# Bias tables read backwards, float32 values in the second attention, norm factors spread by copy and transposes

## The chip, the core and the metric

The kernel runs on one core of one Trainium2 chip. The metric is the time of one execution in device microseconds. Five engines work at once and meet in semaphores: TensorE (PE), VectorE (DVE), ScalarE (ACT), GpSimd (POOL) and SyncE (SP), which issues the DMAs.

## The reference

Two transformer blocks on x of 1024 tokens by 1024 channels, in float32. The first has a gated short convolution beside an attention with 8 heads, shared keys and values of 64 channels, a learned index that picks 256 keys per query, and a bias by distance; then a gated feed-forward. The second has a pooling mixer and then a sliding-window attention with 16 heads in two groups of 8, each group with its own keys and values:

```python
s = einsum('bqhgd,bkhd->bhgqk', qn, kn) + pos_bias      # 128 queries, 256 keys: own block and the one before
s = where(mask, s, NEG_INF)                              # key in (t - 128, t]
m = maximum(max(s, axis=-1), sink)
p = exp(s - m) / (sum(exp(s - m)) + exp(sink - m))
o = einsum('bhgqk,bkhd->bqhgd', p, vn)
y = (o * silu(z)) @ w_out
```

`pos_bias` depends on the distance of query and key alone (32 buckets, one number per bucket and head). Between the parts stand RMS norms: `x * rsqrt(mean(x * x) + eps) * g`, the mean over channels.

## The kernel before, in words

Activations lie with channels on the partitions and tokens along the columns. Every large product is made of float32 parts split in two: `hi` is the value rounded to fp32r, `lo` the rest, and a product is three fp32r products, hi·hi, hi·lo and lo·hi. A plain float32 product is one call too, but the trace has two PE records for it.

The order of the work is written out by hand for each engine: one method per engine and stage (`pe_keys`, `act_keys`, ...), run one after the other. Inside the attentions `pipeline(n, stages)` (line 107) gives each engine its order: at step s it calls each (lag, function) with item s - lag. Engines run their own list in order and wait for named events. The recorded line of nearly all instructions is that of the wrapper that issues them (L67 matmul, L70 transpose, L73 activation, L76 tensor_tensor, L79 scalar_tensor_tensor, L85 tensor_copy, L103 tensor_tensor_reduce, L109 DMA), so the tile names tell them apart.

**Bias tables.** 24 rows of 384 numbers, one row per head, lie in DRAM by falling distance (`constants`, line 3716). `sp_table` (1650) loads for each of 128 queries a row of 256 that starts one number later than the last query's, for 8 heads at once: T1 for the first attention, T2 (two tiles) for the second. The load puts query p where query 127 - p belongs. `pe_flip` (1635) mirrors the 128 partitions by float32 products with a reversed identity, two wide PSUM tiles per table, four products of 512 columns; `act_flip` (1644) copies them back over the table. The first table's flip stands in `pe_qkv` between two projections; the others stand in `pe_keys` (2994) before projections 6 and 8 of 16. Behind it DVE (`dve_qkv`) or POOL (`affine_select` in `pool_attend`, `pool_keys`) finish and mask the table.

**Second attention** (`*_window`, 3303 to 3479). 32 items: 8 pairs of heads j by 4 pairs of token blocks m. For each item:
- PE: scores for both heads in the two row halves of the array (`pe_score2`), one step ahead.
- DVE: `top`, lag 0: four fused operations, score plus table and running maximum (128 columns in place of 256 for two of them when m = 0). ACT: `exps`, lag 0, four exponentials with their sums. POOL: `sink` lag 0 and `total` lag 1, two small additions. DVE: `norm` lag 2, a reciprocal. POOL: `norm` lag 2, 1024 columns times that.
- PE: `turned`, lag 3, eight transposes into two PSUM halves (a ring of three). ACT copies each half to `pt2` as fp32r (p2h), and DVE subtracts (`turned_low`, p2l).
- PE: `values`, lag 4. V stands transposed in `vc`, as hi and lo, each block with 64 columns of zeros beside it, so that a 128-column slice puts a head's output in the upper or lower half of the partitions. Per head and key block three products; blocks 2m (256 columns), 2m + 1 and 2m - 1 (128 each; the last is missing at m = 0).
- Every second item, at lag 5, the finished PSUM tile `o2` (one half, no ring) is multiplied on DVE with z (`stored`), split by ACT (o2h) and, as the last thing of POOL's step, POOL (o2l, `stored_low`). z lies in one single tile, `zs`; SP loads the next one when o2l is done (`sp_z2`, 3348).

After the last item SP, ACT, DVE wait for `WINDOWED` (3483) and the output projection begins.

**Norms.** The sums over channels give, per token on a partition, a factor r. It has to stand along the columns on all partitions. `dve_sums` (827), `dve_diag2` (984) and `dve_start` (1319) make four diagonal 128x128 tiles, identity times r; one float32 product of 512 columns with a tile of ones (`pe_rstd` 842, `pe_rstd2` 991, `pe_r1` 1001) spreads them. There are ten such products.

Of the kernel before, what the change touches and what calls it, by code (L numbers as in the profile page):

```python
# [7 lines left out]
F32 = mybir.dt.float32  # L8
FR = mybir.dt.float32r
# [135 lines left out]
class Net:  # L145
# [36 lines left out]
    def setup(self):  # L182
# [20 lines left out]
        self.flip = small("flip", 128)  # L203
# [69 lines left out]
        self.vc = m("v2c", 12, FR, cols=4096)  # L273
        self.vend = self.sb("v2e", 51, 192, FR, 2048)
        self.nsk = self.sb("nsk", 51, 16, F32, 2816)
        self.T2 = [m(f"t2{i}", 24 + 2 * i, cols=2048) for i in range(2)]
        self.pt2 = [(m(f"p2h{i}", 16 + i, FR), m(f"p2l{i}", 18 + i, FR)) for i in range(2)]
# [523 lines left out]
    def dve_sums(self, e, nm, h, diagonal=True):  # L801
# [175 lines left out]
    def dve_diag2(self, e, nm, h, k):  # L977
# [6 lines left out]
        e.tensor_tensor(nm.dg[h if k else 2 + h].rearrange("p (t c) -> p t c", t=4),  # L984
                        self.ident[:, :].unsqueeze(1).to_broadcast([128, 4, 128]),
                        r[:, 4 * k:4 * k + 4].unsqueeze(2).to_broadcast([128, 4, 128]), ALU.mult).then_inc(
            self.sig["vec"].up(("diag", nm.name, h, k)), 1)

    def pe_rstd2(self, e, nm, h):
        e.wait_ge(*self.at("diag", nm.name, h, 1))  # L990
        e.matmul(self.ps2(nm, h), self.ones[:, :], nm.dg[h], start=True, stop=True).then_inc(
            self.sig["prod"].up(("prod", "rstd", nm.name, h, 1)), 1)

    def pe_r1(self, e, nm):
# [4 lines left out]
        for h in range(2):  # L999
            e.wait_ge(*self.at("diag", nm.name, h, 0))  # L1000
            e.matmul(self.halves[2 * i + h].ap, self.ones[:, :], nm.dg[2 + h], start=True, stop=True).then_inc(
# [174 lines left out]
    def sp_start(self, e):  # L1176
# [8 lines left out]
        e.dma_start(self.flip[:, :], C["flip"]).then_inc(c.up(("c", 0)), 16)  # L1185
# [109 lines left out]
    def dve_start(self, e):  # L1295
# [16 lines left out]
        def rest(h):  # L1312
# [6 lines left out]
            e.tensor_tensor(nm.dg[0].rearrange("p (t c) -> p t c", t=4),  # L1319
                            self.ident[:, :].unsqueeze(1).to_broadcast([128, 4, 128]),  # L1320
                            r.unsqueeze(2).to_broadcast([128, 4, 128]), ALU.mult).then_inc(
# [313 lines left out]
    def pe_flip(self, e, name, T):  # L1635
        for i in range(2):
            p = self.take(e, (name, i))
            e.wait_ge(*self.at("loaded", name))
            for h in range(2):
                c = i * 1024 + h * 512  # L1640
                ins = e.matmul(p[:, h * 512:h * 512 + 512], self.flip[:, :], T[:, c:c + 512], start=True, stop=True)
            ins.then_inc(self.sig["prod"].up(("prod", (name, i))), 1)

    def act_flip(self, e, name, T):
        for i in range(2):
            e.wait_ge(*self.at("prod", (name, i)))
            e.activation(T[:, i * 1024:i * 1024 + 1024], self.ps((name, i)), ACT.Copy).then_inc(
                self.sig["evac"].up(("flipped", name, i), ("free", (name, i))), 1)
# [21 lines left out]
    def act_qkv(self, e):  # L1670
# [6 lines left out]
        for j in range(3):  # L1677
# [6 lines left out]
            if j == 1:  # L1684
                self.act_flip(e, "t1", self.T1)

    def dve_qkv(self, e):
        for hd in range(8):
            t = self.T1[:, hd * 256:hd * 256 + 256]
            e.wait_ge(*self.at("flipped", "t1", hd // 4))  # L1690
            e.tensor_scalar(t, t, self.T1[:, hd * 256:hd * 256 + 1], 8.0, ALU.subtract, ALU.mult).then_inc(
# [2057 lines left out]
```

## Time and profile before

| | |
|---|---|
| median of 3 runs | 2551.67 us (2547.03 to 2552.69) |
| the profiled execution | 2549.82 us, span 2548.0 us |
| PE busy | 2456.4 us, 96% |
| DVE, ACT, POOL busy | 65%, 37%, 24% |
| granted PE clock, mean | 0.988 |
| second attention | about 2307 to 2442 us of the span |

The span runs from the first instruction to the last; the time of the execution has 1.8 us around it. A clock of 1.00 is the full one. Durations are those of single instructions and overlap, since engines take the next one before the last has ended; start-to-start differences are what a further instruction costs.

### The profile page before, as it was taken

What the parts mean: (1) busy time and instruction counts of PE and PEld (TensorE: products, weight loads), DVE (VectorE), ACT (ScalarE), POOL (GpSimd) and SP (SyncE); (2) the same over time, 40 slices, a digit from 0 to 9 for tenths busy, and PEclk for the clock granted to TensorE, in tenths of its full rate; (3) what the DMA queues carried; (4) which work ended last, traced back from release to release, by engine and by line L of the source; (5) the groups of instructions that cost most, each with busy time, mean ns of one, the idle gap of its engine ahead of it and who ended that gap; (6) DMA issues with size and microseconds to landing.
All of it is one profiled execution on the core that took longest, in us unless ns stands there. A gap on an engine that the chain in (4) does not pass through costs nothing.

```text
span 2548.0 us, 32240 instructions
## 1 busy us (share of the span) xinstructions
PE 2456.4 (96%) x12320; PEld 2023.0 (79%) x12320; DVE 1650.6 (65%) x2768; ACT 940.0 (37%) x1837; POOL 620.3 (24%) x516
## 2 busy tenths in 40 slices
PE   7899999998998999999999999999999999999998
PEld 5688888787876788888888877888877787788987
DVE  4599999476327888887644368476586565105833
ACT  5521211485224333333311243233234146226842
POOL 3157422464442000000000220000000045235753
PEclk9999999999999999999999999999999999999999
DMA  5112233202353556653623132332346124542252
GB/s 191 34 42 67 88 95 100 58 2 100 132 186 104 156 182 193 197 181 108 239 83 116 66 99 83 100 99 83 116 165 244 62 66 149 169 133 97 91 166 99
DMA packets 264323, 302.10 MB, mean 119 GB/s; under 512 B 11272, under 2 KB 216556, under 8 KB 264172
## 3 DMA queue, kind: packets, MB, share of 16 engines
q1 hardware_dynamic: 263860, 299.96, 36.0%
q8 instruction: 99, 1.62, 0.3%
q14 instruction: 52, 0.43, 0.1%
q10 hardware_dynamic: 312, 0.09, 0.0%
HBM read 228.15 MB, written 70.29 MB: 117 GB/s over the span
## 4 chain that ended last, share of the span: by engine, by line
PE 65%; DVE 6%; ACT 2%; DMA 1%; issue 1%; POOL 0%; SPq 0%; DVEq 0%; ACTq 0%
PE ps L67 63%; PE ps L70 2%; DVE tmp L76 1%; DVE pwa L76 1%; DVE tmp L79 1%; DVE B2l L76 1%; DMA raw<-in_w_out 1%; DVE wl L76 0%; DVE X L79 0%; DMA raw<-in_w_ffn_gate 0%; ACT wh L73 0%; DVE pwb L76 0%; ACT tmp L73 0%; DVE XO L79 0%; DVE ws L76 0%
## 5 line engine op out<-in xcount | busy, mean ns | idle before, releaser
L76 POOL TENSOR_TENSOR wl<-raw,wh 128x512 fp32r<-128x512 f32 (+1 forms) x224 | 294.2, 1334 | 1563.5 <-ACT wh L73 1563.5
L73 ACT ACTIVATE wh<-raw 128x512 fp32r<-128x512 f32 (+1 forms) x388 | 226.4, 621 | 239.5 <-PE ps L67 176.2
L67 PE MATMUL ps<-B2h,wh 128*128 128x512 f32 x616 | 243.6, 395 | 10.5 <-DVE tmp L76 9.4
L67 PE MATMUL ps<-B2h,wl 128*128 128x512 f32 x616 | 241.4, 392 | 0.0
L67 PE MATMUL ps<-B2l,wh 128*128 128x512 f32 x616 | 241.1, 391 | 0.0
L73 ACT ACTIVATE tmp<-ps 128x512 f32<-128x512 f32 (+5 forms) x161 | 117.2, 738 | 296.9 <-PE ps L67 284.8
L73 ACT ACTIVATE wh<-ws 128x512 fp32r<-128x512 f32 x152 | 94.4, 626 | 294.7 <-DVE ws L76 267.2
L67 PE MATMUL ps<-ah,wh 128*128 128x512 f32 (+1 forms) x608 | 192.6, 393 | 8.6 <-DVE al L76 4.4
L76 DVE TENSOR_TENSOR tmp<-tmp,ps 128x512 f32<-128x512 f32 x204 | 138.5, 684 | 89.9 <-PE ps L67 70.3
L67 PE MATMUL ps<-B3h,wh 128*128 128x512 f32 x448 | 179.6, 401 | 15.0 <-DVE B3l L76 7.6
L67 PE MATMUL ps<-ah,wl 128*128 128x512 f32 (+1 forms) x608 | 190.4, 390 | 0.0
L67 PE MATMUL ps<-al,wh 128*128 128x512 f32 (+1 forms) x608 | 190.4, 390 | 0.0
L67 PE MATMUL ps<-B3l,wh 128*128 128x512 f32 x448 | 176.9, 395 | 0.0
L67 PE MATMUL ps<-B3h,wl 128*128 128x512 f32 x448 | 176.9, 395 | 0.0
L100 DVE MATCH_REPLACE8 sm<-m,sm 128x384 f32<-128x384 f32 (+2 forms) x192 | 167.2, 880 | 0.0
L97 DVE MAX8 m<-sm 128x8 f32<-128x384 f32 (+2 forms) x192 | 161.4, 884 | 0.0
L67 PEld LDWEIGHTS ps<-B2h,wh 128*128 128x128 f32 x616 | 116.6, 189 | 36.1 <-DVE tmp L76 10.6
L76 DVE TENSOR_TENSOR X<-X,ps 128x1024 f32<-128x1024 f32 (+1 forms) x56 | 59.5, 1067 | 131.0 <-PE ps L67 131.0
L67 PEld LDWEIGHTS ps<-ah,wh 128*128 128x128 f32 (+1 forms) x608 | 113.3, 187 | 35.9 <-issue 10.1
L67 PEld LDWEIGHTS ps<-B2h,wl 128*128 128x128 f32 x616 | 116.3, 189 | 24.6
L67 PEld LDWEIGHTS ps<-B2l,wh 128*128 128x128 f32 x616 | 116.6, 189 | 24.0 <-issue 0.2
L67 PEld LDWEIGHTS ps<-ah,wl 128*128 128x128 f32 (+1 forms) x608 | 113.6, 187 | 24.7 <-issue 0.2
(296 smaller groups left out, 5554.7 us busy)
## 6 DMA issues: line engine op xcount, KB each, us to landing
ada<-in_ada_w SPq DMA_DIRECT2D x48, 512.0 KB, 3.6
raw<-in_w_in SPq DMA_DIRECT2D x37, 512.0 KB, 4.3
raw<-in_a_w_in SPq DMA_DIRECT2D x33, 512.0 KB, 4.3
gates<-tmp SPq DMA_DIRECT2D x32, 512.0 KB, 3.0
raw<-in_w_ffn_gate SPq DMA_DIRECT2D x24, 512.0 KB, 5.0
hd<-tmp SPq DMA_DIRECT2D x22, 512.0 KB, 4.1
gf<-hd SPq DMA_DIRECT2D x22, 512.0 KB, 6.8
raw<-in_a_w_out SPq DMA_DIRECT2D x20, 512.0 KB, 3.4
```

The source lines that it names most:

```text
L67: return self.e.matmul(*a, **k) if self.e else Ins()
L70: return self.e.transpose(*a, **k) if self.e else Ins()
L73: return self.e.activation(*a, **k) if self.e else Ins()
L76: return self.e.tensor_tensor(*a, **k) if self.e else Ins()
L79: return self.e.scalar_tensor_tensor(*a, **k) if self.e else Ins()
L97: return self.e.max(*a, **k) if self.e else Ins()
L100: return self.e.match_replace(*a, **k) if self.e else Ins()
```

## The change

- The table in DRAM stands by rising distance. The load then puts each query on its own partition, with the keys in reverse; tables are read through `keys`, a slice with step -1, by DVE (`top`, `top_near`) and POOL (`near`). The mirror products, their copies and the tile `flip` go. Masks and subtraction wait for the load.
- V of the second attention is one float32 tile `V2` without zeros. The transposed shares are copied once, as float32, to four tiles `ptw`: the first head's half by ACT in even items and by DVE in odd ones, the second's by DVE always. The values are one float32 product per head and key block, 64 columns of V, into the upper or lower 64 partitions.
- The norm factors are copied along 128 columns each (one-input copy with a repeated operand), and four transposes take the place of the product with ones.

```diff
-            e.tensor_tensor(nm.dg[i % len(nm.dg)].rearrange("p (t c) -> p t c", t=4),
-                            self.ident[:, :].unsqueeze(1).to_broadcast([128, 4, 128]),
-                            r[:, 4 * k:4 * k + 4].unsqueeze(2).to_broadcast([128, 4, 128]), ALU.mult).then_inc(
+            e.tensor_copy(nm.dg[i % len(nm.dg)].rearrange("p (t c) -> p t c", t=4),
+                          r[:, 4 * k:4 * k + 4].unsqueeze(2).to_broadcast([128, 4, 128])).then_inc(
...
+    def pe_spread(self, e, p, wide):
+        for i in range(4):
+            c = slice(i * 128, i * 128 + 128)
+            ins = e.transpose(p[:, c], wide[:, c], self.ident[:, :])
+        return ins
...
-            e.matmul(p[:, k * 512:k * 512 + 512], self.ones[:, :], nm.dg[i % len(nm.dg)], start=True, stop=True).then_inc(
+            self.pe_spread(e, p[:, k * 512:k * 512 + 512], nm.dg[i % len(nm.dg)]).then_inc(
...
-            if j == 1:
-                self.pe_flip(e, "t1", self.T1)
...
+    def keys(self, T, hd, first, end=256):
+
+        return T[:, hd * 256 + 256 - end:hd * 256 + 256 - first][:, ::-1]
...
-            for odd in (0, 1):
-                e.wait_ge(*self.at("p2lo", n, odd))
-                for blk, c0, c1, p0 in ((2 * m, 0, 256, 128), (2 * m + 1, 128, 256, 384), (2 * m - 1, 0, 128, 0)):
-                    if blk < 0:
-                        continue
-                    V, pc = [self.v2(j // 4, low, blk, odd) for low in (0, 1)], slice(odd * 512 + p0, odd * 512 + p0 + c1 - c0)
-                    ins = self.prods(e, po[:, c + c0:c + c1], V, (PH[:, pc], PL[:, pc]),
-                                     m % 2 == 0 and odd == 0 and blk == 2 * m, m % 2 == 1 and odd == 1 and blk == 2 * m - 1)
+            for blk, c0, c1, p0 in ((2 * m, 0, 256, 128), (2 * m + 1, 128, 256, 384), (2 * m - 1, 0, 128, 0)):
+                if blk < 0:
+                    continue
+                for odd, r in ((0, slice(0, 64)), (1, slice(64, 128))):
+                    e.wait_ge(*self.at("p2t", n, odd))
+                    k = odd * 512 + p0
+                    ins = e.matmul(po[r, c + c0:c + c1], self.V2[:, v + blk * 64:v + blk * 64 + 64], P[:, k:k + c1 - c0],
+                                   start=m % 2 == 0 and blk == 2 * m, stop=m % 2 == 1 and blk == 2 * m - 1)
...
+    def turned2(self, e, n, odd, signal):
+        c = slice(odd * 512, odd * 512 + 512)
+        e.wait_ge(*(self.at("pv2", n - 4) if n >= 4 else self.at(*self.QZ)))
+        e.wait_ge(*self.at("prod", ("p2", n, odd)))
+        to, src = self.PT2[n % 4][:, c], self.ps(("p2", n, odd))
+        ins = e.tensor_copy(to, src) if signal is self.sig["vec"] else e.activation(to, src, ACT.Copy)
+        ins.then_inc(signal.up(("p2t", n, odd), ("free", ("p2", n, odd))), 1)
...
         def turned(n):
-            e.wait_ge(*(self.at("pv2", n - 2) if n >= 2 else self.at(*self.QZ)))
-            for odd in (0, 1):
-                e.wait_ge(*self.at("prod", ("p2", n, odd)))
-                e.activation(self.pt2[n % 2][0][:, odd * 512:odd * 512 + 512], self.ps(("p2", n, odd)), ACT.Copy).then_inc(
-                    self.sig["ahi"].up(("p2hi", n, odd)), 1)
+            if n % 2 == 0:
+                self.turned2(e, n, 0, self.sig["evac"])
...
-                    self.T2[j // 4][:, t + o:t + 256], -1.0, self.nsk[:, 2 * j + odd:2 * j + odd + 1], ALU.add, ALU.min,
+                    self.keys(self.T2[j // 4], (2 * j + odd) % 8, o), -1.0, self.nsk[:, 2 * j + odd:2 * j + odd + 1], ALU.add, ALU.min,
...
+        def turned(n):
+            if n % 2:
+                self.turned2(e, n, 0, vec)
+            self.turned2(e, n, 1, vec)
...
-    dist = np.maximum(255 - np.arange(384), 0)
+    dist = np.maximum(np.arange(384) - 127, 0)
```

## Rows read from the trace of the kernel before

**Rows 1.** the page, part 4: the chain that ended last, by engine, share of the span.

```profile
PE 65%; DVE 6%; ACT 2%; DMA 1%; issue 1%; POOL 0%; SPq 0%; DVEq 0%; ACTq 0%
```

**Rows 2.** stretch, us, busy PE, PEld, DVE, ACT, POOL, granted clock, DMA share, GB/s.

```profile
540.00:560.00 20.00, 19.94 (x229) 16.91 (x225) 13.97 (x52) 16.76 (x37) 12.13 (x17) 1.00 0.01 2
...
2320.00:2340.00 20.00, 17.72 (x165) 16.41 (x161) 15.95 (x63) 17.10 (x58) 12.32 (x16) 0.91 0.27 90
...
2360.00:2380.00 20.00, 20.00 (x200) 18.84 (x197) 17.18 (x63) 17.84 (x66) 16.05 (x19) 1.00 0.25 93
```

**Rows 3.** the chain in order of time: start us, us, what; second attention.

```profile
2345.65 1.02 PE ps L70 x8
2346.67 2.90 PE ps L67 x26
...
2358.45 2.23 PE ps L67 x24
```

**Rows 4.** PE's timeline, second attention: start us, us, instruction.

```profile
2373.24 0.36 PE L67 MATMUL ps<-p2h,v2c 128*128 128x256 f32 x1
...
2374.74 0.39 PE L67 MATMUL ps<-k2h,q2h 64*128 64x256 f32 x2
...
2375.64 1.09 PE L70 MATMUL ps<-ident,tmp 128*128 128x128 f32 x8
2376.49 0.36 PE L67 MATMUL ps<-p2h,v2c 128*128 128x256 f32 x1
...
2378.67 0.39 PE L67 MATMUL ps<-k2h,q2h 64*128 64x256 f32 x2
```

**Rows 5.** PE's timeline, values and transposes of the first attention.

```profile
601.96 1.97 PE L67 MATMUL ps<-pt,vf 128*64 128x128 f32 x32 [0.26 <-ACT pt L73]
603.86 1.09 PE L70 MATMUL ps<-ident,tmp 128*128 128x128 f32 x8
```

**Rows 6.** DVE's timeline, start and end of the second attention.

```profile
2333.74 0.69 DVE L76 TENSOR_TENSOR zs<-zs,ps 128x512 f32<-128x512 f32 x1 [0.44 <-PE ps L67]
...
2423.99 0.69 DVE L76 TENSOR_TENSOR zs<-zs,ps 128x512 f32<-128x512 f32 x1 [0.41 <-DMA zs<-qd]
2424.59 0.48 DVE L103 CUSTOM_DVE_ANT_0 tmp<-ps,t,nsk 128x256 f32<-128x256 f32 x1
...
2426.21 1.29 DVE L76 TENSOR_TENSOR p2l<-ps,p2h 128x512 fp32r<-128x512 f32 x2
2427.41 0.17 DVE L88 RECIPROCAL st<-st 128x4 f32<-128x4 f32 x1
...
2437.63 0.69 DVE L76 TENSOR_TENSOR zs<-zs,ps 128x512 f32<-128x512 f32 x1 [1.52 <-DMA zs<-qd]
...
2443.31 0.69 DVE L76 TENSOR_TENSOR zs<-zs,ps 128x512 f32<-128x512 f32 x1 [3.79 <-DMA zs<-qd]
```

**Rows 7.** POOL's timeline, second attention: sink, total, low part of an output.

```profile
2426.38 0.20 POOL L76 TENSOR_TENSOR st<-st,sk 128x4 f32<-128x4 f32 x1 [0.82 <-DVE st L103]
2426.53 0.20 POOL L76 TENSOR_TENSOR st<-st 128x4 f32<-128x4 f32 x1
2427.11 1.28 POOL L76 TENSOR_TENSOR o2l<-zs,o2h 128x512 fp32r<-128x512 f32 x1 [0.38 <-ACT o2h L73]
```

**Rows 8.** the tile zs: its sixteen loads.

```profile
DMA to landing us min/median/max: 2.6/2.7/4.2
```

**Rows 9.** PE's timeline at the first table's mirror products.

```profile
467.89 3.59 PE L67 MATMUL ps<-t,flip 128*128 128x512 f32 x8
470.92 1.03 PE L67 MATMUL ps<-ah,wh 128*128 128x512 f32 x2
```

**Rows 10.** products with ones, DVE's diagonal, DVE's copies (ns min/median/max; us busy, mean ns).

```profile
L67 PE MATMUL ps<-tmp,ones x16: 590/591/1219, 12.6 to 2115.0; 128*128 128x512 f32 x16
...
L76 DVE TENSOR_TENSOR tmp<-ident,r 128x512 f32<-128x512 f32 x8 | 6.3, 795 | 0.3
...
L85 DVE COPY pt<-ps x48: 281/490/692, 498.2 to 605.0; 128x128 f32<-128x128 f32 x12, 128x256 f32<-128x256 f32 x12, 128x384 f32<-128x384 f32 x12, 128x512 f32<-128x512 f32 x12
```

More of the change, by code:

```diff
@@ L272, in setup @@
         self.K2 = [(m(f"k2h{i}", 8 + 2 * i, FR), m(f"k2l{i}", 9 + 2 * i, FR)) for i in range(2)]
-        self.vc = m("v2c", 12, FR, cols=4096)
-        self.vend = self.sb("v2e", 51, 192, FR, 2048)
+        self.V2 = m("v2f", 12)
         self.nsk = self.sb("nsk", 51, 16, F32, 2816)
         self.T2 = [m(f"t2{i}", 24 + 2 * i, cols=2048) for i in range(2)]
-        self.pt2 = [(m(f"p2h{i}", 16 + i, FR), m(f"p2l{i}", 18 + i, FR)) for i in range(2)]
+        self.PT2 = [m(f"ptw{i}", 16 + i) for i in range(4)]
         self.qb = [(m(f"q2h{i}", 20 + i, FR), m(f"q2l{i}", 22 + i, FR)) for i in range(2)]
@@ L990, in pe_rstd2 @@
         e.wait_ge(*self.at("diag", nm.name, h, 1))
-        e.matmul(self.ps2(nm, h), self.ones[:, :], nm.dg[h], start=True, stop=True).then_inc(
+        self.pe_spread(e, self.ps2(nm, h), nm.dg[h]).then_inc(
             self.sig["prod"].up(("prod", "rstd", nm.name, h, 1)), 1)
@@ L1000, in pe_r1 @@
             e.wait_ge(*self.at("diag", nm.name, h, 0))
-            e.matmul(self.halves[2 * i + h].ap, self.ones[:, :], nm.dg[2 + h], start=True, stop=True).then_inc(
+            self.pe_spread(e, self.halves[2 * i + h].ap, nm.dg[2 + h]).then_inc(
                 self.sig["prod"].up(("prod", "rstd", nm.name, h, 0)), 1)
@@ L1631, in pe_qkv @@
             self.gemm(e, ("q", j), self.unit(("q", j), self.w8(W, C_Q + 128 * j)), h)
-            if j == 1:
-                self.pe_flip(e, "t1", self.T1)
[L1635 to L1648, printed above, removed]
+    def keys(self, T, hd, first, end=256):
+        return T[:, hd * 256 + 256 - end:hd * 256 + 256 - first][:, ::-1]
     def sp_table(self, e, name, T, h0):
@@ L1930, in top_near @@
                     e.wait_ge(*self.at("lfree", n - 7))
-                near = self.T1[:, hd * 256 + 256 - s1:hd * 256 + 256]
+                near = self.keys(self.T1, hd, 256 - s1)
             e.tensor_tensor_reduce(L[:, s0:s1], self.ps(key)[:, 0:s1 - s0], near, -0.125, mf if b > 1 else 3.0e38,
@@ L1948, in pool_attend @@
     def pool_attend(self, e):
-        t1 = self.T1[:, :].rearrange("p (h c) -> p h c", h=8)[:, :, 128:256]
+        t1 = self.T1[:, :].rearrange("p (h c) -> p h c", h=8)[:, :, 0:128]
         e.wait_ge(*self.at("t1", 7))
-        e.affine_select(out=t1, in_=t1, compare_op=ALU.is_ge, fill=NEG, base=0, pattern=[[0, 8], [-1, 128]],
+        e.affine_select(out=t1, in_=t1, compare_op=ALU.is_ge, fill=NEG, base=-127, pattern=[[0, 8], [1, 128]],
                         channel_multiplier=1).then_inc(self.sig["gps"].up(("t1c",)), 1)
@@ L3130, in act_keys @@
             if j == 12:
-                e.wait_ge(*self.at("zv2"))
                 e.wait_ge(*self.at("prod", "v2t"))
-                for kv in (0, 1):
-                    for hi, of in self.v2_blocks(kv, 0):
-                        e.activation(hi, of(self.ps("v2t")), ACT.Copy).then_inc(self.sig["ahi"].up(("v2hi", kv)), 1)
+                e.activation(self.V2[:, :].rearrange("p (k i c) -> p k i c", k=2, c=64),
+                             self.ps("v2t")[:, :].rearrange("p (i k c) -> p k i c", k=2, c=64), ACT.Copy).then_inc(
+                    self.sig["evac"].up(("v2",), ("free", "v2t")), 1)
             if j >= 2:
@@ L3159, in dve_keys2 @@
                         ALU.subtract).then_inc(self.sig["vlo"].up(("k2lo", kv)), 1)
-    def v2(self, kv, low, blk, odd):
-        m = 16 * kv + 8 * low + blk
-        if m == 31:
-            return self.vend[:, 64 - 64 * odd:192 - 64 * odd]
-        return self.vc[:, 128 * m + 64 - 64 * odd:128 * m + 192 - 64 * odd]
-    def v2_parts(self, kv):
-        rows = lambda p: p.rearrange("p (i c) -> p i c", c=128)
-        c, n = 2048 * kv, 7 if kv else 8
-        yield rows(self.vc[:, c:c + 128 * n])[:, :, 64:128], None
-        if kv:
-            yield self.vc[:, c + 960:c + 1024], None
-    def v2_blocks(self, kv, low):
-        c = 2048 * kv + 1024 * low
-        n = 7 if kv and low else 8
-        rows = lambda p: p.rearrange("p (i c) -> p i c", c=128)
-        yield rows(self.vc[:, c:c + 128 * n])[:, :, 64:128], lambda p: rows(p[:, 0:128 * n])[:, :, 64 * kv:64 * kv + 64]
-        if n == 7:
-            yield self.vend[:, 64:128], lambda p: p[:, 896 + 64 * kv:960 + 64 * kv]
     def dve_keys(self, e):
@@ L3722, in constants @@
     invc = np.stack([w / np.minimum(t + 1, w) for w in (2, 4, 8, 16)]).astype(np.float32).reshape(1, 64)
-    return {"ident": np.eye(128, dtype=np.float32), "flip": np.eye(128, dtype=np.float32)[::-1].copy(), "oneh": oneh, "invc": invc}
+    return {"ident": np.eye(128, dtype=np.float32), "oneh": oneh, "invc": invc}
 _INS = ["x", "g_mix", "w_in", "b_gate", "conv_w", "w_branch_a", "w_branch_b", "w_out", "rel_bias", "g_ffn",
```

60 lines of the change are left out of this document (15 added, 45 removed).

## The prediction

> **What bounds the kernel now.** I read the page first: the chain that ended last lies on TensorE (PE) for 65% of the span, on VectorE (DVE) for 6% [rows 1]. That is an average; the busy time by stretches says where another engine is close. A change of one stage must be priced in that stage, so I went to the second attention (2307 to 2442 us). There PE shows 20.00 us of 20 while DVE, ScalarE (ACT) and GpSimd (POOL) show 17.18, 17.84 and 16.05 [rows 2]: PE sets the pace, but three engines stand right behind it. The chain of waits agrees: over four items it is only PE, 15.03 us from transposes to transposes (2345.65 to 2358.45 + 2.23) [rows 3], so 7.5 us for two items. The question is what is late next once PE has less to do.
>
> **The change, part by part.**
>
> *Values of the second attention (PE).* An item with three key blocks per head has 18 fp32r products of 128x128 weights now. They take from 2376.49 to the next scores at 2378.67, 2.18 us; with two blocks (m = 0) 2373.24 to 2374.74, 1.50 us [rows 4]. After it they are plain float32 with 64 columns of V, the two heads in the two column halves of the array. The first attention has exactly this form with 128 moving columns: 32 instruction records (a float32 product is two) in 603.86 - 601.96 = 1.90 us, that is 0.059 us a record and 0.24 us for a pair of heads and one block [rows 5]. With 256 columns I take twice the streaming, 0.45 us. So an item costs 2 x 0.24 + 0.45 = 0.93 us, m = 0 0.69 us: 1.25 and 0.81 us less, 24 x 1.25 + 8 x 0.81 = 36 us of PE. Of this only what the next bound leaves is gained.
>
> *What is late next.* DVE per two items now: the product with z 0.60 (start to start), two times four maxima of 1.62, two reciprocals of 0.08, and four subtractions, 1.20 a pair, 2426.21 to 2427.41 [rows 6]. The four subtractions become three copies; the first attention copies the same shape in 692 ns, against about 685 here, so each stands for 0.6 [rows 10]. DVE: 0.6 + 3.24 + 0.16 + 1.8, 5.8 to 6.0 us of two items. ACT loses three of four copies of 0.5 us, falling to about 5.3; PE comes to 7.5 - 2.3 = 5.2. None of them is the new bound, I think. It is a loop round one buffer, zs: product with z on DVE (0.60), maxima of the item behind it, until POOL's sum of the sink starts (2426.38 - 2424.59 = 1.79), that and the total on POOL (2 x 0.15), the low part of the output (1.28) [rows 6, 7], the DMA of the next z, median 2.7 us to landing [rows 8], some 0.06 of semaphores. Sum 6.73 us; where the item behind has m = 0, two of its maxima are of 128 columns and it is 0.27 less. POOL does one such store in two items and reaches it only behind the sink, so the loop can't be cut shorter. Before the change it had 0.8 us of air. Thirteen rounds, seven at 6.73 and six at 6.46, are 85.9 us; the fourteenth has no maxima in it and I take 5.7, as between the last two (2443.31 - 2437.63) [rows 6]. The first product with z, now at 2333.74, comes 0.81 + 1.25 = 2.1 us earlier, at 2331.7. The fifteenth is then at 2331.7 + 91.6 = 2423.3, against 2437.63: 14.3 us. Behind it PE has two items of values, 2 x 1.25 = 2.5 us less. The stage gives **17 us**. New is that PE's values wait for a copy that stands behind the four maxima on DVE, with the next scores queued behind them on PE; the copy is made a step (3 us) ahead of them and has four tiles in place of two, so I cost it at nothing. Without that step of air it would be the 1.2 us of two copies per two items. Ends: 22 + 2.5 + 2 if DVE's 5.9 us were the pace, and 7 if the loop and the in-order queues between them cost another 0.7 us a round.
>
> *Mirror products gone (PE).* The first table's four are 3.59 us in one row, and the following product is slowed until about 471.3: 3.4 us of PE's path [rows 9]. The second's two pairs are sixteen records at that pace, 6.9 us, where PE is busy throughout. Together **10.3 us**. ACT's six copies of 1 us and the wait on them lay beside PE. The table's loads stay where they were on SP's queue, and mask and subtraction wait for the load instead, so nothing gets later. If the start of the first attention takes its time from another chain, the first 3.4 are lost: 6.9 is the lower end.
>
> *Norms' factors.* Ten times a float32 product of 512 columns (two records, 0.43 us apart, 590 ns long) becomes four transposes at the 0.107 us that eight in 0.85 us show ahead of the values [rows 10, 4]: 0.43 us less each, twice that at the start where the records take up to 1219 ns. DVE's diagonal, 795 ns in the mean, becomes a copy without a second tensor. No row has it: above, it is the 692 ns of a copy from PSUM; below, the 281 ns that the shortest copies take, at 128 columns [rows 10]. I take 0.5, half-way, which matters in three places where DVE is the one waited for. 10 x 0.43 + 0.8 + 3 x 0.25 = 5.9, of which I count **5**, with 1 and 7 as the ends, since some products lie in PE's pauses.
>
> *Reversed tables.* Every maximum of the second attention and 48 additions on POOL in the first now read one operand backwards. No row shows such a read. I take the forward price, because the streams stay one element a step; a gain is excluded, since the operations are bounded by their other operand too. As the other bound I take half the rate: copies of 128 and 512 columns take 281 and 692 ns [rows 10], 1.07 ns a column, so 0.27 us more for each 256-column maximum. Weighed among the rivals.
>
> *V, its zeros, the mirror's load.* ACT's and DVE's splits and POOL's memsets run while PE does its long products; nothing waits for them at the end. Zero.
>
> Sum: 17 + 10.3 + 5 = 32.3 us off the profiled execution's 2549.82 us. Fresh runs have their median at 2551.67, 1.9 above it, so I put 2551.67 - 32.3 = **2519 us**.
>
> **The rivals.**
>
> *PE keeps the pace.* If two column halves with 256 moving columns don't overlap, or each change between row halves, full array and column halves costs more than the 0.1 to 0.2 us that the first attention shows, an item's values take near 1.9 us and the stage saves 24 x 0.3 = 7 us: 2551.67 - 7 - 15.3 = 2529. The overlap of 128-column pairs speaks against it.
>
> *Backward reads are slow.* Eight maxima of 0.27 us more per two items: DVE 5.9 + 2.2 = 8.1, above today's 7.5; the stage then costs 15 x 0.6 = 9 us, less 4.5 at its ends. With the 15.3 elsewhere 2541. POOL's additions in the first attention have air (12.13 us of 20 busy in 540 to 560 [rows 2]).
>
> *DVE rather than the loop.* Should landing or sink come sooner than I reckon, the pace is 5.9: 2510.
>
> *Elsewhere is hidden.* The stage gives 17, but the first attention and the norms give back most: 17 + 6.9 + 1 = 25, 2527.
>
> *PE's clock falls, and it gets slower.* In the second attention PE would be at work 5.2 of 6.6 us. Where it waited some 2 us in a row, in 2320 to 2340, the granted clock is 0.91, that is, part of the stretch at the lower level of 1.2 GHz; in 2360 to 2380 it is 1.00, the 2.4 GHz level [rows 2]. At the lower level all through, PE needs 10.4 us for two items, 2.9 more than today: 15 x 2.9 = 43 us, less the 15.3 elsewhere, 2579. It decides from a mean clock below about 0.6 in this stage. The first attention has the same three kinds of products, DVE and ACT waits between them, and clock 1.00 in 540 to 560 [rows 2], so I give it little. The Trainium skill (TensorE: Matmul & The Clock Gate, Part 4: PE-mode transpose) says that transposes don't count as busy for the clock in the same way; the change raises their share, and by that rule it would be this rival. The 540 to 560 stretch has such transposes in every item and doesn't bear it out.
>
> The Trainium skill (TensorEngine Tiling (Array Packing), Key Properties) has it that a change of the tiling mode drains the engine; the change adds one per item, and if a drain were a whole instruction's length it would be the first rival. No row here separates that.
>
> **How the numbers follow.** Forecast 0.62, PE keeps the pace 0.07, slow backward reads 0.08, DVE the pace 0.08, elsewhere hidden 0.11, clock falls 0.04. The range 2508 to 2538 takes in the four nearer cases and the ends of the terms (24.5 + 10.3 + 7 above, 7 + 6.9 + 1 below); backward reads in part and the clock stay outside. A measurement of this kernel can tell 0.2%, 5 us, from no change. Only the clock, and backward reads at more than I reckon, reach no change or worse: faster 0.94, same 0.02, slower 0.04.
>
> **What the profile after would show.** Products with z 6.4 to 6.9 us apart, each right behind a landing of zs, and PE with pauses of half a microsecond per item; 0.93 us from first values to next scores; maxima still 0.48 us and POOL's additions as long as before; the clock 1.00 in the stage; no gap where the mirror products were. I am wrong if the rounds are 7.2 us or more, if DVE shows no idle time ahead of the product with z, or if the stage's gain turns up again as a wait in the last projection.

## The result and the profile after

The changed kernel takes 2525.49 us (median of four runs, 2521.16 to 2526.76) against 2551.43 us before: 0.9898 of it, with a 95% interval of 0.9881 to 0.9916. That is 26 us less; the forecast was 32.3 less and the range 2508 to 2538 holds it. A second set of runs gave 2526.05 us and 0.9900 (0.9884 to 0.9917). The profiled execution has a span of 2524.9 us, 23.1 less than the one of before.

The page, part 1 (first line) and part 4, by engine and by line, answers to [rows 1]:

```profile
PE 2420.2 (96%) x12140; PEld 1982.2 (79%) x12140; DVE 1638.4 (65%) x2749; ACT 913.3 (36%) x1782; POOL 617.6 (24%) x514
...
PE 62%; DVE 8%; DMA 2%; POOL 2%; ACT 1%; issue 1%; SPq 0%; DVEq 0%; ACTq 0%
PE ps L67 61%; DMA zs<-qd 1%; PE ps L70 1%; DVE tmp L76 1%; DVE tmp L103 1%; POOL o2l L76 1%; DVE pwa L76 1%; DVE B2l L76 1%; DVE wl L76 1%; DVE tmp L79 1%; DMA raw<-in_w_ffn_gate 0%; DVE X L79 0%; DVE pwb L76 0%; DVE zs L76 0%; DVE XO L79 0%
```

TensorE's share of the chain fell from 65% to 62%; DMA rose from 1% to 2% and POOL from 0% to 2%, and the load of zs and its low part o2l now have rows of their own. The stretches, columns as in [rows 2]:

```profile
540.00:560.00 20.00, 19.93 (x223) 16.80 (x222) 14.29 (x50) 16.39 (x37) 11.12 (x16) 1.00 0.01 2
2320.00:2340.00 20.00, 18.44 (x197) 14.20 (x197) 17.27 (x65) 16.68 (x62) 15.62 (x19) 1.00 0.24 81
2360.00:2380.00 20.00, 17.35 (x186) 13.32 (x185) 17.05 (x64) 15.94 (x59) 16.34 (x21) 1.00 0.28 93
```

In 2360 to 2380 PE fell from 20.00 to 17.35 us of 20, and no other engine went up to fill the stretch. Four engines between 16 and 17.4 of 20 at the full granted clock are the sign of a loop: something is waited for that is no engine's work. The chain in order of time shows it (start us, us, what), one round:

```profile
2376.52 0.69 DVE zs L76
...
2378.90 0.35 POOL st L76 x2
2379.25 1.25 POOL o2l L76
2380.51 3.24 DMA zs<-qd
2383.78 0.69 DVE zs L76
```

Between the first line and POOL's stand four maxima of 0.40 us each. Product with z, maxima, the sums on POOL, the subtraction, the load of the next z, product with z: 7.26 us here, and no piece of PE in it. Before, the same stretch was PE alone [rows 3]. The tile zs, over its sixteen rounds (count: ns min/median/max; the third line is what DVE's product waited for, us and times; the last is its load):

```profile
L76 DVE TENSOR_TENSOR zs<-zs,ps x16: 687/687/691, 2321.4 to 2421.3; 128x512 f32<-128x512 f32 x16
...
L76 POOL TENSOR_TENSOR o2l<-zs,o2h x16: 1270/1284/1292, 2324.1 to 2422.7; 128x512 fp32r<-128x512 f32 x16
...
  DMA zs<-qd: 11.9, 13
...
DMA to landing us min/median/max: 2.6/2.8/4.3
```

DVE waited for the landing in thirteen rounds, where it had been seven. The fourteen rounds counted below run from the first product with z to the fifteenth; they last 6.75 us in the mean, but 7.2 to 7.3 us where the load took 3.2 us, the first, third, fifth, seventh and ninth. PE's timeline of one item, which answers to [rows 4]:

```profile
2351.28 0.33 PE L67 MATMUL ps<-k2h,q2h 64*128 64x128 f32 x2 [0.58 <-DVE st L103]
...
2352.17 1.09 PE L70 MATMUL ps<-ident,tmp 128*128 128x128 f32 x8
2353.19 1.09 PE L67 MATMUL ps<-ptw,v2f 128*64 128x256 f32 x12
2354.21 0.39 PE L67 MATMUL ps<-k2h,q2h 64*128 64x256 f32 x2
```

The values take 1.02 us (2353.19 to 2354.21) where they took 2.18. DVE's groups (us busy, mean ns | idle before):

```profile
L103 DVE CUSTOM_DVE_ANT_0 tmp<-ps,t,nsk 128x256 f32<-128x256 f32 x112 | 47.9, 477 | 8.5 <-PE ps L67 7.9 <-DMA qd<-tmp 0.6
...
L85 DVE COPY ptw<-ps 128x512 f32<-128x512 f32 x48 | 31.6, 685 | 2.2 <-PE ps L70 2.1
...
L85 DVE COPY tmp<-r 128x512 f32<-128x512 f32 x8 | 4.2, 531 | 0.3
```

### The profile page after: what moved, and what is told of

Same layout as the page of the kernel before. It is cut to its first block, busy times and chain, and to the rows that moved or that the text cites. A ratio compares the mean times of both kernels' runs of the same rounds, so it can differ in the third digit from the quotient of the medians.

```text
span 2524.9 us, 31761 instructions
## 1 busy us (share of the span) xinstructions
PE 2420.2 (96%) x12140; PEld 1982.2 (79%) x12140; DVE 1638.4 (65%) x2749; ACT 913.3 (36%) x1782; POOL 617.6 (24%) x514
## 4 chain that ended last, share of the span: by engine, by line
PE 62%; DVE 8%; DMA 2%; POOL 2%; ACT 1%; issue 1%; SPq 0%; DVEq 0%; ACTq 0%
PE ps L67 61%; DMA zs<-qd 1%; PE ps L70 1%; DVE tmp L76 1%; DVE tmp L103 1%; POOL o2l L76 1%; DVE pwa L76 1%; DVE B2l L76 1%; DVE wl L76 1%; DVE tmp L79 1%; DMA raw<-in_w_ffn_gate 0%; DVE X L79 0%; DVE pwb L76 0%; DVE zs L76 0%; DVE XO L79 0%
## 5 line engine op out<-in xcount | busy, mean ns | idle before, releaser
L67 PE MATMUL ps<-B2h,wh 128*128 128x512 f32 x616 | 243.5, 395 | 10.7 <-DVE tmp L76 9.6
L67 PEld LDWEIGHTS ps<-B2h,wh 128*128 128x128 f32 x616 | 116.5, 189 | 36.1 <-DVE tmp L76 10.8
```

Source lines behind the costliest of these rows:

```text
L67: return self.e.matmul(*a, **k) if self.e else Ins()
```

## Where the 23 us of the profile lie

All from timelines of the two profiled executions:

| stretch | before | after | gained |
|---|---|---|---|
| first maximum of the second attention to first product with z | 26.44 | 24.91 | 1.5 |
| fourteen rounds, to the fifteenth product with z | 103.89 | 94.44 | 9.45 |
| from there to the first product of the last projection | 4.90 | 2.95 | 1.95 |
| start of the kernel to first maximum of the second attention | 2307.31 | 2296.51 | 10.8 |
| last projection to the end | 105.48 | 106.14 | -0.7 |

The stage gave 12.9 us, everything else 10.1.

## Experiments

**Each part alone.** Three kernels: the kernel before with one of the three parts of the diff each, in short:

```
# norms
-            e.matmul(p[:, k * 512:k * 512 + 512], self.ones[:, :], nm.dg[i % len(nm.dg)], start=True, stop=True).then_inc(
+            self.pe_spread(e, p[:, k * 512:k * 512 + 512], nm.dg[i % len(nm.dg)]).then_inc(
# tables
-                self.pe_flip(e, "t1", self.T1)
...
-                near = self.T1[:, hd * 256 + 256 - s1:hd * 256 + 256]
+                near = self.keys(self.T1, hd, 256 - s1)
# values
-                    ins = self.prods(e, po[:, c + c0:c + c1], V, (PH[:, pc], PL[:, pc]),
...
+                    ins = e.matmul(po[r, c + c0:c + c1], self.V2[:, v + blk * 64:v + blk * 64 + 64], P[:, k:k + c1 - c0],
```

> The kernel before with the norms' part alone (copy and four transposes in place of the product and the product with ones); tables and values as before. My forecast gave this part 5 us of gain, summed from the products' and transposes' own durations; the trace of the changed kernel suggests that less than 2 us of it arrives, since what each norm gains is given back at the next wait for VectorE, for a load or for the clock. Theory: 2547 to 2551 us, ratio 0.998 to 1.000, with the sixteen norms each 0.3 us shorter in the trace. Rival (the norms are on the path to their full sum): 2545 to 2547 us. Rival (the transposes cost more than the product with ones saved): over 2553 us.

> The kernel before with the tables' part alone (no mirror products, no copies of them, reads backwards); norms and values as before. Theory: the mirror products of the first table give 3.4 us and those of the second 6.7 us at the place, some 1 us of it is given back in the first attention; the second attention runs at the pace of before (7.2 to 7.8 us from one product with z to the next), since maxima that read backwards cost the same: 2541 to 2543 us, ratio 0.996 to 0.997. Rival (backward reads are dear somewhere): the rounds of the second attention grow over 7.8 us and the sum is 2546 us or more. Rival (the mirrors were hidden beside other work): 2549 us or more.

> The kernel before with the values' part alone (float32 values in two halves of the array's columns, four places for the turned shares); tables and norms as before. Theory: the whole gain is in the stage of the second attention: it starts 1 to 2 us earlier, its fourteen rounds take 94 to 95 us instead of 103.9 and its tail is 2 us shorter: 2536 to 2539 us, ratio 0.994 to 0.996, and the rounds are those of the changed kernel (6.5 us and 7.2 us in turn), bound by the one tile for z and not by TensorE. Rival (the three parts help one another): less than 9 us alone, and rounds longer than in the changed kernel.

| part alone | median us | ratio to before | 95% interval | forecast | worth |
|---|---|---|---|---|---|
| norms | 2546.76 | 0.9987 | 0.9979 to 0.9996 | 5 | 3.3 |
| tables | 2540.14 | 0.9958 | 0.9945 to 0.9970 | 10.3 | 10.7 |
| values | 2537.40 | 0.9952 | 0.9938 to 0.9966 | 17 | 12.2 |

The last column is 2550.19 us, the median of before beside them, times one minus the ratio. The three add up to 26.2 us, the whole change measured 26: within their intervals, 3 to 4 us to either side for the tables and the values each, the parts don't help or hinder one another. The values came out as expected. The tables gave all of their 10.3 us; the 1 us that was expected to be given back was not. The norms' median lies in the range of the rival that grants them their full sum (2545 to 2547 us) and their ratio in that of the theory, so this run doesn't decide between the two. With the values alone the fourteen rounds take 94.1 us (94.4 in the changed kernel), with the tables alone 103.95 (103.9 before). So the loop belongs to the values' part, and reading the tables backwards costs the rounds nothing.

**The changed kernel without the norms' part, beside the changed kernel again.** Edit of the first, in each place of the norms:

```
-            self.pe_spread(e, p[:, k * 512:k * 512 + 512], nm.dg[i % len(nm.dg)]).then_inc(
+            e.matmul(p[:, k * 512:k * 512 + 512], self.ones[:, :], nm.dg[i % len(nm.dg)], start=True, stop=True).then_inc(
```

> The changed kernel without the norms' part: tables and values as changed, the products and the products with ones of before. The forecast gave the norms 5 us; norms alone measured 0.9987 [0.9979, 0.9996] of before, 3.4 us. Theory (some 3 us of the 5.5 us that the norms' instructions save are on TensorE's path): 2527 to 2530 us, 2 to 5 us over the changed kernel. Rival (the norms give their whole sum): 2530 to 2532 us. Rival (nothing of it is on the path): 2524 to 2527 us, no more than the changed kernel.

> The changed kernel once more, beside the one without norms and on the same chip, so that the two are compared directly and a second profile of it shows what differs from one execution to the next: 2522 to 2528 us; the rounds of the second attention as before within 0.1 us each. The low-clock stretches (495 to 510 us and those of the middle stages) may stand elsewhere or be missing, and the landmarks between 500 and 2300 us with them by up to 4 us; the rival reading, that the change itself brings the low clock at the start of the first attention (0.80 and 0.86 in two stretches of 10 us against 1.00 and 0.83 before), expects it at the same place and size again.

Without the norms' part 2527.45 us, 0.9909 (0.9894 to 0.9924); with it 2526.05, 0.9900 (0.9884 to 0.9917). Here the part is worth 1.4 us, less than the 2 that the theory asked for, and the intervals overlap; alone it was worth 3.3 with an interval of 1 to 5.4. I take 1 to 4 from both together, less than the 5 forecast; the interval of the part alone doesn't exclude 5. The profile without the norms' part also had a shorter second attention, and not by its edit: of the five loads of z that have the queries' loads right behind them two landed after 2.7 us, where all five took more than 3.0 us in both profiles of the changed kernel. Its fourteen rounds took 92.72 us against 94.44 and 94.72. Up to the first maximum of that stage the norms are worth 1.1 and 2.1 us in these profiles. PE's timeline of the first norm shows one place where the gain gets lost. Before:

```profile
12.63 2.07 PE L67 MATMUL ps<-tmp,ones 128*128 128x512 f32 x2
14.49 1.48 PE L70 MATMUL ps<-ident,xn 128*128 128x128 f32 x8
18.22 0.42 PE L67 MATMUL ps<-ah,wh 128*72 128x512 f32 x1 [2.25 <-DVE al L76]
```

After:

```profile
12.40 1.11 PE L70 MATMUL ps<-ident,tmp 128*128 128x128 f32 x4
13.31 1.73 PE L70 MATMUL ps<-ident,xn 128*128 128x128 f32 x8
18.11 0.65 PE L67 MATMUL ps<-ah,wh 128*72 128x512 f32 x1 [3.07 <-DVE al L76]
```

From the spread to the transposes behind it were 1.86 us and are 0.91. But the first product of the index stage starts at 18.11 against 18.22: its wait for DVE's al grew from 2.25 to 3.07 us. The forecast counted 0.8 us for this place. It also shows another way in which gain can be lost: the product that starts at 18.11 takes 0.65 us against 0.42 for the same shape, and the granted clock over 18 to 20 us is 0.53 against 0.70, part of the stretch at the lower level behind that wait.

On the clock the second profile agrees with the rival reading. At the start of the first attention PE is busy 7.84 to 7.85 of 10 us in 490 to 500, and the granted clock, here in the changed kernel's first profile in 490 to 500 and 500 to 510, is low behind that pause:

```profile
490.00:500.00 10.00, 7.85 (x49) 5.18 (x47) 4.31 (x18) 5.69 (x20) 3.57 (x3) 0.80 0.01 2
500.00:510.00 10.00, 9.88 (x95) 7.40 (x91) 5.89 (x28) 7.41 (x27) 7.48 (x10) 0.86 0.00 0
```

The second has 0.87 and 0.79, the kernel before 1.00 and 0.83. But it isn't there every time. The kernel with the values head by head (below) has the changed kernel's instructions up to the second attention, and shows

```profile
490.00:500.00 10.00, 7.84 (x64) 5.47 (x64) 5.22 (x22) 7.15 (x26) 4.19 (x4) 1.00 0.01 2
500.00:510.00 10.00, 9.88 (x109) 7.51 (x111) 7.02 (x35) 8.09 (x28) 8.62 (x12) 1.00 0.00 1
```

So the same instructions run with and without the low stretch, and the first attention from the start of its first product with values to the end of its last takes 111.4 us with it and 108.5 without; 109.9 before. Of the twelve profiles of this study ten have a granted clock under 1.00 somewhere in 490 to 510 us and two have not, this one and that of the tables alone. Whether the change makes the low stretch likelier or longer, these few profiles can't tell. In the comparison of the two profiles it took back 1.5 of the 4 us that the changed kernel had gained by the start of that stage. Between the two profiles of the changed kernel the same instructions of VectorE start up to 3.5 us later in the second at one place (719 us) and 1.0 us earlier at another (from 2020 us), while the spans differ by 0.8. A difference of a few microseconds between two profiles in those stages is therefore no sign of an edit; the sizes of the parts come from the timed runs.

**A second tile for z.** The smaller values leave three tiles free. z is loaded two rounds ahead into two tiles in turn:

```
         self.zs = self.sb("zs", 51, 512)
+        self.zz = [self.zs, m("zsb", 13, cols=512)]
...
-        e.wait_ge(*(self.at("z2lo", m - 1) if m else self.at("prod", "v2")))
+        e.wait_ge(*(self.at("z2lo", m - 2) if m > 1 else self.at("prod", "v2")))
...
-                self.sp_z2(e, n // 2 + 1)
+                self.sp_z2(e, n // 2 + 2)
```

The product, the copy and the subtraction use zz of the pair's parity, and each tile has its own load semaphore.

> The changed kernel with a second tile for z (one of the three that the smaller values freed), so that z is loaded two rounds ahead. Theory (the loop product with z, copy to o2h, subtraction to o2l, load of z sets the pace of the second attention): products with z no longer stand right behind the landing of z; the rounds fall from a mean of 6.74 us to the pace of the next bound, VectorE's 5.9 to 6.3 us in each pair of items, so the stage is 6 to 11 us shorter: 2514 to 2520 us, and 0.985 to 0.988 of the kernel before. Rival (TensorE sets the pace): the rounds stay within 0.15 us of what they are, 2524 to 2527 us, and z is there long before its product. Rival (GpSimd sets it, with two subtractions, divisions and sums in each round): rounds of 6.4 to 6.7 us, 2521 to 2525 us.

2512.12 us (2511.31 to 2515.44), 0.9852 (0.9839 to 0.9866) of the kernel before: the fastest kernel of the study, 13 us under the changed one by the medians and 12 by the ratios. The fourteen rounds take 84.3 us, 6.02 in the mean. DVE's timeline has three products with z, none behind a landing:

```profile
2340.11 0.67 DVE L76 TENSOR_TENSOR zs<-zs,ps 128x512 f32<-128x512 f32 x1
...
2346.69 0.69 DVE L76 TENSOR_TENSOR zsb<-zsb,ps 128x512 f32<-128x512 f32 x1 [0.25 <-PE ps L67]
...
2352.68 0.67 DVE L76 TENSOR_TENSOR zs<-zs,ps 128x512 f32<-128x512 f32 x1
```

The stretches and, for 2349 to 2362 us, the chain by line:

```profile
2320.00:2340.00 20.00, 19.46 (x212) 15.19 (x210) 18.49 (x72) 18.02 (x68) 18.70 (x24) 1.00 0.47 158
2340.00:2360.00 20.00, 18.95 (x202) 14.75 (x202) 18.59 (x71) 17.09 (x64) 17.84 (x22) 1.00 0.34 115
2360.00:2380.00 20.00, 18.93 (x204) 14.75 (x206) 18.86 (x74) 17.59 (x66) 18.41 (x25) 1.00 0.36 126
```

```profile
by line: POOL tmp L76 43.1%; POOL o2l L76 28.5%; POOL st L76 13.0%; DVE tmp L103 12.2%; DVE zs L76 5.2%; issue 2.2%; DVE st L88 1.7%; DVE st L103 0.3%
```

All four engines rose to between 17 and 19.5 of 20 us. Theory holds: the loop set the pace. Without it the rounds come to what DVE alone was reckoned to need, 5.8 to 6.0, but that DVE is the next bound isn't shown by that: the chain has 85% POOL in it, which was not expected.

**The queries' loads behind z's landing.** In the changed kernel every second round of the first ten is 7.2 us, where the forecast has 6.73, and its z lands after 3.2 us, not 2.75. SP issues the next queries' loads right behind that z:

```profile
2353.29 0.38 SPq L109 DMA_DIRECT2D q2h<-qd  x1
```

The edit lets them wait until it has landed:

```
                 e.wait_ge(*self.at("prod", ("s2", 4 * j - 5)))
+                if j > 2:
+                    e.wait_ge(*self.at("zs", 2 * j - 5))
                 self.sp_queries(e, j)
```

> The changed kernel; the loads of the queries for the head pairs 3 to 7 are issued only once the z tile issued just ahead of them has landed. In the changed kernel the z loads with these two loads right behind them land after 3.2 us, the others after 2.7 to 2.8 us, and the rounds with a late z last 7.2 us against 6.5 us. Theory (the landing is a term of the round, one for one): those landings fall to 2.8 us, and the rounds that held them fall by 0.4 to 0.5 us each, some 2 us in all over five rounds. Rival (the longer rounds are long because of the shorter maxima and products at the edge of a head pair, not because of the load): the landings fall and the rounds stay in turn at 6.5 and 7.2 us.

DVE's timeline:

```profile
2337.51 0.69 DVE L76 TENSOR_TENSOR zs<-zs,ps 128x512 f32<-128x512 f32 x1 [0.32 <-DMA zs<-qd]
...
2344.05 0.69 DVE L76 TENSOR_TENSOR zs<-zs,ps 128x512 f32<-128x512 f32 x1 [0.46 <-DMA zs<-qd]
...
2350.85 0.69 DVE L76 TENSOR_TENSOR zs<-zs,ps 128x512 f32<-128x512 f32 x1 [0.46 <-DMA zs<-qd]
...
2357.29 0.69 DVE L76 TENSOR_TENSOR zs<-zs,ps 128x512 f32<-128x512 f32 x1 [0.36 <-DMA zs<-qd]
```

Rounds of 6.54, 6.80 and 6.44 us; each z lands after 2.6 to 2.8 us. The fourteen rounds take 91.59 us against 94.44, and 91.6 was the forecast's sum. The landing enters the round one for one: the five landings fell by 2.57 us in all, and their five rounds by 2.56; the other 0.3 us come from the other nine rounds. That the sum meets the forecast's to 0.1 us is luck, since two profiles of the changed kernel differ by 0.3 in it. The single execution took 2520.84 us, which fits, but proves nothing by itself.

**The values head by head.** In the changed kernel neighbouring products go to different column halves. Here all of one head come first:

```
-            for blk, c0, c1, p0 in (...):
-                for odd, r in ((0, slice(0, 64)), (1, slice(64, 128))):
+            for odd, r in ((0, slice(0, 64)), (1, slice(64, 128))):
+                for blk, c0, c1, p0 in (...):
```

> The changed kernel with the values' products in another order: all of one head (one half of the array's columns), then all of the other, so that neighbours no longer lie in different halves. In the changed kernel the twelve records of an item take 1.02 us, the halves in turn. Theory (the halves run beside each other, and TensorE has 2.5 to 3 us of air in a 20 us stretch): the twelve records take 1.3 to 2.0 us, and since the loop through the z tile sets the pace the rounds grow by less than that, 0 to 0.6 us of the 0.6 to 2.0 us added. Rival (TensorE keeps the pace): rounds longer by the whole of what is added, 0.6 us or more. Rival (the halves do not overlap at all): the twelve records still take 1.02 us and nothing changes.

> The kernel with two z tiles (rounds of 6.0 us, TensorE busy 18.9 of 20 us, GpSimd 18.4) with the values' products head by head. Theory (with the loop gone the engines are nearly level, so TensorE's added time is on the path): rounds longer by most of what the products add, 0.5 to 1.5 us each, 2518 to 2530 us. Rival (the halves do not overlap): 2512 us as with two z tiles. Rival (GpSimd alone sets the pace and covers it): rounds of 6.0 to 6.2 us, under 2515 us.

PE's timeline with one z tile, head by head:

```profile
2356.19 1.57 PE L67 MATMUL ps<-ptw,v2f 128*64 128x256 f32 x12
2357.69 0.39 PE L67 MATMUL ps<-k2h,q2h 64*128 64x256 f32 x2
```

The twelve records take 1.50 us in place of 1.02: the two column halves do run beside each other, and a third of the time hangs on the order. But not in every item. Where a head has two key blocks the order changes nothing: eight records take 0.82 us head by head (here with two z tiles), and 0.82 in turn as well where no wait follows them.

```profile
2355.61 0.88 PE L67 MATMUL ps<-ptw,v2f 128*64 128x256 f32 x8
2356.43 0.39 PE L67 MATMUL ps<-k2h,q2h 64*128 64x256 f32 x2
```

In the trace's starts the overlap shows in both orders. In turn, the second head's record starts 0.007 us behind the first head's. Head by head with three blocks, the second head's first product starts 0.49 us behind the first head's first, while four records of the first head are still to start or have just started. PE's busy time in 2360 to 2380, 17.35 us in the changed kernel, is

```profile
2360.00:2380.00 20.00, 19.58 (x188) 15.39 (x186) 16.77 (x65) 15.53 (x59) 16.56 (x22) 1.00 0.36 123
```

and yet the fourteen rounds take 94.40 us against 94.44 (the single execution took 2522.39 us). PE's work grew by 0.48 us in each item with three blocks and nothing came of it: PE did not keep the pace. With two z tiles the same edit is dear: 2520.54 us, 0.9877 (0.9861 to 0.9894), 8.4 us over the kernel without it by the medians and 6.4 by the ratios, rounds of 6.36 us for 6.02, and

```profile
2340.00:2360.00 20.00, 20.00 (x195) 15.70 (x193) 17.46 (x67) 16.80 (x64) 16.98 (x23) 1.00 0.41 145
```

PE has no air left. The same work costs nothing beside the loop and 6 to 8 us once the loop is gone; in the profiles 4.7 us of it lie in the fourteen rounds and 2.0 between the stage's first maximum and the first product with z. The rounds grew by 0.34 us, under the 0.5 that was expected at least. PE's added work is 0.72 us in the mean round (24 items of 0.48 in sixteen rounds), and PE had 0.3 us of air in each (18.9 of 20 us busy).

**GpSimd's small total on VectorE.** On top of the two z tiles:

```
-            e.tensor_tensor(sm, sm, es, ALU.add).then_inc(self.sig["gps"].up(("all2", n)), 1)
...
+            e.tensor_tensor(sm, sm, es, ALU.add).then_inc(vec.up(("all2", n)), 1)
+            e.wait_ge(*self.at("all2", n))
             e.reciprocal(rd, sm).then_inc(vec.up(("share2", n)), 1)
```

> The kernel with two z tiles, in which GpSimd's small sum of the totals (128x4, 0.35 us, one an item) moves to VectorE, just ahead of the reciprocal that reads it. Theory (GpSimd, with two divisions of 1.87 us, one subtraction of 1.24 us and four small sums of 0.35 us in a round of 6.0 us, sets the pace once the z loop is gone): GpSimd gives 0.7 us a round, VectorE takes on 0.2 us, and the rounds fall to 5.6 to 5.9 us: 2507 to 2511 us. Rival (VectorE or TensorE sets it): rounds of 6.0 us or a little longer, 2512 to 2516 us.

2517.53 us, 0.9866 (0.9851 to 0.9881): by the medians 5 us slower than with it on GpSimd, by the ratios 3.6, and the two intervals overlap. The profile is clearer: rounds of 6.17 us for 6.02. The theory that GpSimd alone sets the pace failed. The expectation had read a row wrongly: 0.35 us are two such sums, not one, so GpSimd gave 0.3 us a round and not 0.7. And VectorE took more than 0.2:

```profile
2351.32 0.14 DVE L76 TENSOR_TENSOR st<-st 128x4 f32<-128x4 f32 x1
2351.50 0.18 DVE L88 RECIPROCAL st<-st 128x4 f32<-128x4 f32 x1
```

0.18 us from the sum's start to the reciprocal's, more than 0.3 in every second item, and

```profile
2340.00:2360.00 20.00, 18.89 (x200) 14.50 (x197) 19.80 (x79) 17.37 (x64) 17.19 (x16) 1.00 0.34 123
```

VectorE at 19.80 of 20. So GpSimd was not the only one near the bound: relief of 0.3 us there and a load of 0.6 us (0.18 and 0.45) on VectorE made the round longer. Which engine, or which order among the three, holds the rounds at 6.02 us with two z tiles stays open.

## Why the prediction was right, step by step

**What bounds the kernel, what is late next: right.** The loop round zs was named with its links, and each was there: product 0.69, four maxima 1.6, two sums on POOL 0.35, subtraction 1.25, landing 2.6 to 2.8, product. From the product to POOL's sums it is 2.38 us, put at 2.39. The second tile removed it and the pace fell to that of the engines; more work on PE left it alone.

**Rounds: 12.2 us forecast, 9.45 measured; a term mis-sized.** The step that failed is "the DMA of the next z, median 2.7 us to landing". Before the change four of the sixteen loads took 3.1 to 3.2 us as well; PE covered it then, and the median hid it. In five rounds the landing was 3.2 us, so they lasted 7.2 to 7.3, and that is what the prediction itself gave as a sign of being wrong ("the rounds are 7.2 us or more"). The mean, 6.75, stayed within its 6.4 to 6.9, and more than half of the rounds are at the forecast pace. With this cause taken away the fourteen rounds took 91.59 us; the forecast was 91.6. Its other terms were right, each to within 0.1 us.

**Start and tail: 2.1 and 2.5 us forecast, 1.5 and 1.95 measured.** An item's values were put at 0.93 us for three blocks and 0.69 for two; they take 1.02 and 0.82. The 0.059 us a record came from the longest row of the first attention, thirty-two records; short rows there cost more a record; one of twelve takes 0.81 us, 0.068 each, in the kernel before. And the eight transposes ahead of the values last 1.02 us to their start (2352.17 to 2353.19) where they took 0.85 ahead of full-width products [rows 4]. So an item gains 2.18 - 1.02 - 0.17 = 0.99 us, not 1.25, and one with two blocks 1.50 - 0.82 - 0.17 = 0.51, not 0.81. At the start (one of each) that is 1.5 us, at the tail (two with three blocks) 2.0, as measured. The 0.17 us could have been read before the change. Behind the transposes of [rows 5], in the kernel before, the next row is

```profile
604.88 1.31 PE L67 MATMUL ps<-pt,vf 128*64 128x128 f32 x20
```

and 603.86 to 604.88 is the same 1.02 us for eight transposes ahead of float32 products in column halves. The Trainium skill (TensorEngine Tiling (Array Packing), Key Properties) says that a change of tiling mode drains the engine. These 0.17 us stand at such a change and agree with it in sign; it is far from the whole instruction that the first rival needed. The products behind the transposes also differ from the former ones in type and width, and no run separates that from the change of mode.

**Mirror products: 10.3 us forecast, 10.7 measured** with that part alone, and in the profiles 3.4 at the first table and 6.9 at the second, both as forecast. ScalarE's copies and the waits moved to the load cost nothing.

**Norms: 5 us forecast, 1 to 4 measured; a term mis-sized.** The step that failed is "of which I count 5". The savings are real at their place, but the 0.95 us at the start went almost whole into the wait for DVE's al. Where else up to three microseconds were lost the runs don't resolve. The ends 1 and 7 hold it. The copy itself, put at 0.5 us, takes 0.43 in eight of ten places and 1.10 and 1.27 in the other two.

**Reversed reads at the forward price: right.** The 256-column maxima take 477 ns backwards, 476 before; the 34 additions on POOL of a backward table 728 ns against 732:

```profile
L76 POOL TENSOR_TENSOR tmp<-t,sm 128x256 f32<-128x256 f32 x34 | 24.4, 728 | 12.5 <-PE ps L70 12.5
```

```profile
L76 POOL TENSOR_TENSOR tmp<-t,sm 128x256 f32<-128x256 f32 x34 | 24.5, 732 | 11.2 <-PE ps L70 11.2
```

**V, zeros, copies: right at zero.** The copies stand at 685 ns, as put, and no wait of the values names them: PE's values wait 12.4 us in all, 23 times, for the product with z, which frees their PSUM tile. So the loop holds PE too, through that tile.

**The rivals.** PE keeps the pace: refuted by the order of the values. Backward reads: refuted by the row above. The clock: 1.00 from 2320 to 2420, with PE at 16.8 to 18.4 of 20 us up to 2380 and transposes in every item, so the rule of the Trainium skill (TensorE: Matmul & The Clock Gate, Part 4: PE-mode transpose), that they don't count as busy in the same way, did no harm here. The stage's one low stretch, a granted clock of 0.66 over 2315 to 2320, stands behind a pause of 2.0 us at its start; before, 2325 to 2330 has the same 0.66 behind a pause of 2.05. DVE the pace: not in this kernel, but its 5.9 us is near what two tiles give (6.02), where POOL and PE stand just as close. Elsewhere hidden: it named 2527 and the kernel came out at 2525.5, but not by its mechanism; the tables alone gave their 10.7 us in the timed runs, the first attention's 3.4 among them, and it was the stage itself that fell short of 17.

The sum: 17 became 12.2 to 12.9, 10.3 stayed, 5 became 1 to 4. The mechanism was right, and a fifth of the forecast gain did not come.

## What to carry to other kernels

When an engine gets faster, write out the loop through the one buffer behind it, link by link, and take the DMA's term from the rounds in which something else is in flight, not from the median. Then look whether the change frees the room for a second buffer: here that was worth nearly half as much again as the change. Whether an engine is the bound can be asked by giving it more work: what cost nothing beside the loop cost 6 to 8 us when the loop was gone. And before a small difference between two kernels is put down to the edit, look at what else differs between their profiles: here the landings of z, which the edit doesn't touch, made one stage 2 us shorter.

## What the runs showed that was not expected

- How much float32 products in different column halves overlap hangs on their order, but only in the longer run: twelve records take 1.02 us with the halves in turn and 1.50 us one half after the other, eight take 0.82 either way.
- A z load of 256 KB mostly lands 0.5 us later when two loads of 512 KB are issued within 1 us behind it (3.2 against 2.7 us), though it was issued first. In the eight profiles with one z tile and these loads behind it 35 of 40 landed after 3.0 us or more and 5 after 2.6 to 2.7; what lets those five through the runs don't show.
- A broadcast copy of 128x512 takes 427 ns on DVE, where the product with the identity took 693; but single ones took more: 1.10 us at 1498.89 in the changed kernel, where GpSimd ran a 1.30 us operation from 1498.41 on (the copy ended 0.28 us after it), and a product 1.54 us at 814.29 before, beside GpSimd's from 813.98. Neither engine waits for the other's result there. What they share was not tested.
- With the same instructions and the same pause of 2.2 us ahead of the first attention, the granted clock over 490 to 510 us was 1.00 in one profile (the values head by head) and 0.83 in others (the changed kernel, twice).
